# Loads, first products and first-pair preparation reordered around the attention loop of a hybrid decoder step

**Profiler page.** How to read it: one execution, slowest core, us unless ns; L and a number is a source line. 1 busy time by engine, 2 the same in 40 slices (tenths; PEclk the granted TensorE clock), 3 DMA queues, 4 the chain that set the end, 5 groups by cost and what they waited for, 6 DMA issues and landing times.

```text
span 1502.6 us, 28088 instructions
## 1 busy us (share of the span) xinstructions
PE 1372.8 (91%) x12232; PEld 1280.4 (85%) x12232; DVE 911.8 (61%) x1201; ACT 594.0 (40%) x814; POOL 291.3 (19%) x296
## 2 busy tenths in 40 slices
PE   4799999876788888899988999999999999999996
PEld 1599999754677777599768999999999999999996
DVE  2742333468567776832679878777787765443455
ACT  3311221275565543422354434434344334333332
POOL 0000000000021222112615333323333210020123
PEclk7899999898899999999999999999999999999998
DMA  9432111154100002220212222112221147755361
GB/s 344 137 103 71 54 46 43 54 190 168 58 3 4 3 7 65 81 118 38 109 62 70 85 85 85 60 68 85 85 85 61 67 155 252 253 164 178 130 217 66
DMA packets 60345, 150.62 MB, mean 100 GB/s; under 512 B 7144, under 2 KB 29176, under 8 KB 59312
## 3 DMA queue, kind: packets, MB, share of 16 engines
q1 hardware_dynamic: 60224, 148.84, 28.4%
HBM read 124.19 MB, written 23.02 MB: 98 GB/s over the span
## 4 chain that ended last, share of the span: by engine, by line
PE 78%; DVE 13%; ACT 4%; issue 2%; DMA 2%; SPq 1%; DVEq 0%; ACTq 0%
PE ps L1221 18%; PE ps L711 18%; PE ps L1300 17%; PE ps L1231 10%; PE ps L816 4%; DMA raw<-ada 2%; PE ps L1155 2%; PE ps L1124 1%; PE ps L758 1%; PE ps L692 1%; PE ps L773 1%; DVE S L2172 1%; DVE mx L2174 1%; PE ps L1176 1%; PE ps L787 1%
## 5 line engine op out<-in xcount | busy, mean ns | idle before, releaser
L711 PE MATMUL ps<-XS,spl 128*128 128x344 f32 x1872 | 297.0, 321 | 7.2 <-DVE XS L2112 7.2
L711 PEld LDWEIGHTS ps<-XS,spl 128*128 128x128 f32 x1872 | 295.9, 189 | 7.9 <-issue 7.1
L1300 PE MATMUL ps<-XS,OPS 128*128 128x344 f32 x1056 | 169.0, 320 | 0.0
L1300 PEld LDWEIGHTS ps<-XS,OPS 128*128 128x128 f32 x1056 | 166.7, 188 | 0.7 <-DVE XS L2643 0.3
L1221 PE MATMUL ps<-XT,OPS 128*128 128x344 f32 x960 | 160.7, 319 | 0.0
L1231 PE MATMUL ps<-XS,OPS 128*128 128x344 f32 x960 | 158.4, 320 | 0.0
L1231 PEld LDWEIGHTS ps<-XS,OPS 128*128 128x128 f32 x960 | 153.2, 188 | 0.0
L1221 PEld LDWEIGHTS ps<-XT,OPS 128*128 128x128 f32 x960 | 152.7, 188 | 0.2 <-DVE OPS L2610 0.2
L1221 PE MATMUL ps<-XS,OPS 128*128 128x344 f32 x720 | 122.0, 323 | 5.1 <-DVE OPS L2610 5.1
L2105 DVE TENSOR_TENSOR spl<-raw,spl 128x1024 fp32r<-128x1024 f32 x26 | 31.8, 1225 | 154.2 <-ACT spl L1351 154.2
L1221 PEld LDWEIGHTS ps<-XS,OPS 128*128 128x128 f32 x720 | 116.3, 190 | 5.4 <-DVE OPS L2610 5.4
(11 more groups left out here) (373 smaller groups left out, 2256.8 us busy)
## 6 DMA issues: line engine op xcount, KB each, us to landing
raw<-ada SPq DMA_DIRECT2D x48, 512.0 KB, 5.2
raw<-up SPq DMA_DIRECT2D x34, 512.0 KB, 4.3
g_dram<-Z SPq DMA_DIRECT2D x22, 516.0 KB, 6.0
WR<-down SPq DMA_DIRECT2D x22, 512.0 KB, 4.9
WR<-down SPq DMA_DIRECT2D x11, 1024.0 KB, 4.8
raw<-w_in SPq DMA_DIRECT2D x20, 512.0 KB, 3.5
XF<-g_dram SPq DMA_DIRECT2D x28, 344.0 KB, 6.0
GR<-g_dram SPq DMA_DIRECT2D x16, 344.0 KB, 4.4
```

The costliest lines, as they stand in the source:

```text
L711: mm = nc.tensor.matmul(ps[:, 3 * bank_set + t, 0:SL], w[:, a, k * P:(k + 1) * P], x[:, k, b, t * SL:(t + 1) * SL], start=(k == order[0] a ...
L1300: mm = nc.tensor.matmul(ps[:, BANKS[x], 0:SL], w, v, start=(p == 0 and f == 0 and term == 0), stop=(p == PAIRS - 1 and f == 1 and term == 2))
```

**Timings so far.**

| what | value |
|---|---|
| time, median of 3 runs | 1513.2 us (1510.78 to 1514.26) |
| profiled execution, its own time | 1504.39 us |
| span of the profiled execution | 1502.6 us |
| mean granted TensorE clock | 0.966 |
| PE busy | 1372.8 us, 91% |
| DVE busy | 911.8 us, 61% |
| ACT busy | 594.0 us, 40% |
| chain that ended last, PE | 78% |
| chain that ended last, DVE | 13% |
| data moved in the first of 40 slices (37.6 us each) | 344 GB/s |

**Reference program.**

```
mod  = silu(c) @ w_ada + b_ada                      # shift, scale, gate, twice
h    = rmsnorm(x) * (1 + sc1) + sh1
proj = h @ w_in                                      # 20 tiles of 128 columns
p_rwkv, q, k, v = split(proj)
y_rwkv = rwkv7(p_rwkv)                               # 8 heads, taken as 4 pairs
y_swa  = sink_attention(rope(q), rope(k), v)         # window 128, sinks; samples use a cache
x = x + g1 * rmsnorm(concat(y_rwkv, y_swa) @ w_out)
x = x + g2 * rmsnorm(conv_ffn(rmsnorm(x) * (1 + sc2) + sh2))
# rwkv7: decay and rate from low-rank products, keys normalised per head, bonus = sum(r*k*r_k) * v
```

**Modification.** Constants that are not used early (`shift_st`, `low16`, `lora`, `g_up`) and the rotary table are loaded later, behind the first projection weights. The first two projection products are interleaved by slice of the input, the third one's weights get a split buffer of their own, and the two first weights' low parts are made between the first slices of the input. The first scores stand ahead of the transposes of the cache rows. In the attention loop the bonus goes from iteration 5 to 6, and VectorE's and ScalarE's pieces with it; on VectorE `kf` goes from 2 to 3, `kk` from 4 to 5, `alpha` from 5 to 6, `kappa` and `beta` from 6 to 7, and the bonus behind the first normalisation.

```diff
+        (spl_third,), _ = place([("spl_third", [P, 2, D], F32R)], PT0 + 4 * 4 * PW)
...
+        def split_of(n):
+            return spl_third[:] if n == 2 else spl[:, n % 2]
...
-            for i, (dst, src) in enumerate([(cst, "consts"), (low16, "low16"), (par, "params"), (shift_st, "shift_st"),
-                                            (lora, "lora"), (g_up, "g_up")]):
-                dma(dst[:], io[src], consts_in)
+            dma(cst[:], io["consts"], consts_in)
+            dma(par[:], io["params"], consts_in)
             for i in range(4):
                 dma(xT[:, 2 * i:2 * i + 2], io["xT"][:, 2 * i:2 * i + 2], x_in[i])
-            dma(rope, io["rope"], s("rope_in"))
...
             tiles("ada", 4, ADA_A, ada_used)
             for n in range(4):
                 load(io["w_in"][n], n, ada_used, ADA_A - 3 + n)
+                if n == 2:
+                    dma(rope, io["rope"], s("rope_in"))
+            for dst, src in ((shift_st, "shift_st"), (low16, "low16"), (lora, "lora"), (g_up, "g_up")):
+                dma(dst[:], io[src], s("late_in"))
...
-            for n in range(PC):
+            def product_row(n, k):
+
+                for term, (a, b) in enumerate(((0, 0), (0, 1), (1, 0))):
+                    for t in range(3):
+                        mm = nc.tensor.matmul(ps[:, 3 * n + t, 0:SL], spl[:, n, a, k * P:(k + 1) * P], XS[:, k, b, THIRDS[t]],
+                                              start=(k == 0 and term == 0), stop=(k == KD - 1 and term == 2))
+                return mm
+
+            for k in range(KD):
+                pe.wait_ge(h_lo, k + 1)
+                for n in range(2):
+                    if k == 0:
+                        pe.wait_ge(w_lo, n + 1)
+                    mm = product_row(n, k)
+                    if k == KD - 1:
+                        mm.then_inc(proj_ready, 1)
+            for n in range(2, PC):
                 pe.wait_ge(w_lo, n + 1)
-                if n >= 2:
-                    pe.wait_ge(proj_out, n - 1)
-                product(n % 2, spl[:, n % 2], XS[:], (lambda k: (h_lo, k + 1)) if n == 0 else None).then_inc(proj_ready, 1)
-
+                pe.wait_ge(proj_out, n - 1)
+                product(n % 2, split_of(n), XS[:]).then_inc(proj_ready, 1)
...
             pe.wait_ge(proj_out, PC)
-            pe.wait_ge(s("v_turned"), 2)
-            for i, c in enumerate((18, 19)):
-                mm = nc.tensor.transpose(ps[0:NS, 6, i * P:(i + 1) * P], PT[:, c, PO + T:PW], ident)
-            mm.then_inc(s("kvrow_turned"), 1)
...
-            FIRST = {1: ("decay", "sig_decay"), 2: ("rate", "sig_rate"), 3: ("norm", "k_floor"), 5: ("bonus", "bonus")}
+            FIRST = {1: ("decay", "sig_decay"), 2: ("rate", "sig_rate"), 3: ("norm", "k_floor"), 6: ("bonus", "bonus")}
...
             scores(0)
+            pe.wait_ge(s("v_turned"), 2)
+            for i, c in enumerate((18, 19)):
+                mm = nc.tensor.transpose(ps[0:NS, 6, i * P:(i + 1) * P], PT[:, c, PO + T:PW], ident)
+            mm.then_inc(s("kvrow_turned"), 1)
             scores(1)
...
+            act.wait_ge(raw_in[2], (ADA_A // 4 + 1) * 16)
+            nc.scalar.activation(spl_third[:, 0], raw[:, 2], ACT.Copy).then_inc(w_hi, 1)
             for n in range(PC):
-                if n + 2 < PC:
+                if 1 <= n < PC - 2:
...
-                     4: [("root", 2), ("expr", 2)], 5: [("exps", 2)]}
+                     4: [("root", 2), ("expr", 2)], 6: [("exps", 2)]}
...
-            for n in range(2):
-                dve.wait_ge(w_hi, n + 1)
-                w_low(n, n).then_inc(w_lo, 1)
...
             for k in range(KD):
                 nc.vector.tensor_scalar(xT[:, k, 0:T], xT[:, k, 0:T], gs1[:, k, 0:1], mod[:, k, 0:1],
                                         ALU.mult, ALU.add).then_inc(h_ready, 1)
+                if k < 2:
+                    dve.wait_ge(w_hi, k + 1)
+                    w_low(k, k).then_inc(w_lo, 1)
                 if k >= 1:
                     low(k - 1)
...
-                if n + 2 < PC:
+                if n == 0:
+                    dve.wait_ge(w_hi, 3)
+                    nc.vector.tensor_tensor(spl_third[:, 1], raw[:, 2], spl_third[:, 0].bitcast(F32), ALU.subtract).then_inc(w_lo, 1)
+                    dve.wait_ge(s("late_in"), 16 * 4)
+                elif n + 2 < PC:
...
-            FIRST = {1: ["scan"], 2: ["kf"], 3: ["rkk"], 4: ["kk"], 5: ["alpha"], 6: ["kappa", "beta"], 7: ["ends"]}
+            FIRST = {1: ["scan"], 3: ["kf", "rkk"], 5: ["kk"], 6: ["alpha"], 7: ["kappa", "beta", "ends"]}
...
-                if i == 5:
+                normalise(2 * i)
+                if i == 6:
                     piece_of("bonus", 0, 0)
-                normalise(2 * i)
```

More of the change, by code:

```diff
@@ L721, in _ @@
                 if g == 1:
-                    pe.wait_ge(consts_in, 16 * 6)
+                    pe.wait_ge(consts_in, 16 * 2)
                     pe.wait_ge(sq_used, KD)
@@ L730, in _ @@
             ada_turn(ADA_A // 4 - 1, 0, ADA_A * 9 - 36)
-            for n in range(PC):
+            def product_row(n, k):
[13 more added lines that the diff above has]
+            for n in range(2, PC):
                 pe.wait_ge(w_lo, n + 1)
-                if n >= 2:
-                    pe.wait_ge(proj_out, n - 1)
-                product(n % 2, spl[:, n % 2], XS[:], (lambda k: (h_lo, k + 1)) if n == 0 else None).then_inc(proj_ready, 1)
+                pe.wait_ge(proj_out, n - 1)
+                product(n % 2, split_of(n), XS[:]).then_inc(proj_ready, 1)
+            pe.wait_ge(s("late_in"), 16 * 4)
             pe.wait_ge(s("rotated"), 5)
@@ L2073, in _ @@
             nc.vector.memset(eps[:, 1:2], GN_EPS).then_inc(zeros_set, 1)
-            dve.wait_ge(consts_in, 16 * 6)
+            dve.wait_ge(consts_in, 16 * 2)
             for k in range(KD):
@@ L2123, in _ @@
             dve.wait_ge(h_lo, KD)
-            nc.vector.memset(PT[:, :, 0:PO], 0.0).then_inc(mod_ready, 1)
-            dve.wait_ge(mod_ready, 1)
             def rotate(c, n):
@@ L2147, in _ @@
                 dve.wait_ge(proj_out, n + 1)
+                if n == 2:
+                    nc.vector.memset(PT[:, :, 0:PO], 0.0).then_inc(mod_ready, 1)
+                    dve.wait_ge(mod_ready, 1)
                 if c in ROTATED:
```

**Outcome.** Run time went down by 1.3%.

| | kernel before | changed kernel |
|---|---|---|
| time, median | 1513.2 us (1510.78 to 1514.26) | 1491.56 us (1489.42 to 1495.9) |
| profiled execution, its own time | 1504.39 us | 1491.56 us |
| its span | 1502.6 us | 1489.6 us |
| mean granted TensorE clock | 0.966 | 0.969 |
| PE busy | 1372.8 us | 1374.9 us |

The ratio is 0.9865, 95% interval 0.9825 to 0.9904: 21.6 us off the median. Two later, larger samples of the kernel before have medians of 1511.76 us (25 executions) and 1509.42 (13); against these the changed kernel takes 20.2 and 17.9 us less. The two spans differ by 13.0 us only. So the two traces must be read stage by stage, and a difference of 8 us between them needs an explanation of its own.

A forecast was written before the change was run, and what follows sets the result against it. The prediction took TensorE, 91% busy and holding 78% of the chain of waits, to bound the kernel. Its terms 4.5 + 1.5 + 3.5 + 8.5 + 2 made 20 us off 1513.2, giving 1493 us, range 1486 to 1503.

The forecast's parts named there:

- three places ahead of the recurrence: Start, start of attention and attention loop, where TensorE is not streaming, all before 400 us; together 20 us less.
- the loop's tables: Attention loop: the 22.0 us iteration falls to about 9, the following one with the bonus grows 4 to 5; net minus 8.5.
- late loads: Start: 0.71 MB of constants and the 1.06 MB rotary table leave the modulation tiles' way, 5.1 us, counted as 4.5.
- first scores ahead: Start of attention: scores ahead of the cache rows' transposes take 3.5 us off VectorE's 3.69 us wait.
- interleaving: First projection product: two products interleaved fill the gaps left by VectorE's pacing, 1.5 us.
- The rate piece: Attention loop: VectorE's earlier 11.02 us block on the rate goes, worth about 2 us, since ScalarE held TensorE there too.
- Behind the loop everything is as before: Behind the attention loop: nothing changes, so the 20 us gained before it should stay.
- The forecast's way to a slower end: Behind the loop: TensorE with fewer pauses granted 2% less clock over 1110 us, plus 22 us, giving 1515; slower 0.03.

**Why the prediction was right.**

It forecast 1493 us as a sum of 20 us in three places ahead of the recurrence. The measured time is 1491.56, 21.6 less than before, and the parts, each put into the kernel before alone, come to 11.1 (the loop's tables) + 6.3 (late loads) + 2.6 (first scores ahead) + 0.5 (interleaving) = 20.5 us; the first two are resolved, the last two are not. (The parts were measured against the larger samples of the kernel before, against which the changed kernel takes 20.2 and 17.9 us less.)

That the total came so close is in part luck, since the errors of its terms cancel. Between the first traces of both kernels the recurrence starts 20.9 us earlier, made up thus: 6.9 before the attention loop (forecast 6.0), 3.8 from the scores (3.5), minus 2.6 in iteration 1 for a wait that the forecast lacked, 4.1 in iteration 3 (2), 7.0 in iterations 4 to 6 (8.5), and 1.8 in the rest of the loop, of which 1.6 in iteration 2, where the granted clock was 1.00 for 0.88.

**Main cause: the loop's tables.** In the attention loop several engines take turns, and pieces of work for the recurrence are spread over its iterations by tables. In the kernel before, VectorE took the piece `kk`, which needs a root that ScalarE makes at the end of iteration 4, into that same iteration and stood 4.41 us; another piece, the bonus, followed ahead of the normalisation of iteration 5, so that iteration took 22.0 us where an undisturbed one takes 8.7. With the tables and the bonus's place alone changed it took 9.4 us and the kernel 1500.68 us for 1511.76. The prediction said about 9 for this iteration: right. It said 4 to 5 for the bonus in the next: 5.8 in the changed kernel, 7.1 with the tables alone. So this term, forecast at 8.5, is 7.0 over iterations 4 to 6 in the changed kernel (39.3 to 32.3 us), and 5.6 with the tables alone, where iteration 6 ran at a granted clock of 0.74 (0.88 in the changed kernel): the mechanism was right, the term 1.5 too large. How much of it is `kk`'s and how much the bonus's place was not tried; they were moved together.

**The rate piece, forecast at 2 us.** The piece `kf`, which takes the rate that ScalarE makes, had blocked VectorE for 11.02 us at the end of iteration 2. Moved on by one iteration it waits for nothing, and iteration 3 fell from 17.7 to 13.6 us: 4.1, and the same 4.1 with the tables alone. The forecast was half of that; part of the gain is TensorE's clock, granted at 0.90 in that iteration before and at 1.00 after, which the sum left out. With the tables unmoved the same iteration took 20.4 us at 0.75 in two other traces, of the late loads alone and of the interleaving alone, so the term has no fixed size.

**Late loads, forecast at 4.5 us.** The mechanism was right: transfers that are not needed early stood in front of the modulation tiles. With these loads alone moved the kernel took 1505.48 us for 1511.76, 6.3 less (1.8 to 9.4, going by the interval). The first tile behind the inputs reached TensorE at 22.48 us and the first product started at 51.51; in four traces with an unchanged start the tile came at 26.27 to 27.21 and the product at 54.52 to 55.93, so they gained 3.8 to 4.7 and 3.0 to 4.4 us. The prediction divided 1.77 MB by 344 GB/s, the mean of a slice of 37.6 us, and got 5.1. In the stretch in which TensorE waits, from 8.00 to 27.21 us, the transfers ran at 413 GB/s, at which these bytes take 4.3, and that fits better. The Trainium skill states in "DMA: Bandwidth & Descriptors", section "Two DMAs through the same engine are not ordered", that descriptors of one queue on one engine start in order; the trace agrees as far as it goes, the first tile reaching TensorE 3.8 to 4.7 us earlier where the bytes taken out from ahead of it are worth 4.3.

**Interleaving, forecast at 1.5 us.** The prediction took all the excess of the first 54 matmuls (10.94 us, against 8.6 when streaming) for gaps in VectorE's delivery, which a second product would fill. The gaps were there, a slice every 1.87 us for 1.4 us of matmuls. What the sum left out is the clock: after 7.07 us without work TensorE was granted 0.58 of its clock in the first 5 us of the products, and 0.67 after the change, and with the gaps filled this loss is paid. The first two products together take 24.44 us in the changed kernel, against 22.9 when streaming. All twenty are 1.0 us shorter there, and 0.6 with the interleaving alone, where the kernel took 1508.92 us for 1509.42. The low parts of the weights, now made between the slices, belong to this part too: in the changed kernel the first product starts at 49.99, 1.5 us earlier than with the late loads alone.

**First scores ahead, forecast at 3.5 us.** The prediction took VectorE's wait of 3.69 us for the first scores off the whole. The wait went, and counted from the end of the projection products the first mask came 3.8 us earlier with this part alone. The step that failed is that this gain stays: the modulation tiles of iteration 1 were requested at 299.49, behind the gather of the cache, and TensorE, now early, waited for them; iteration 1 took 14.5 us for 12.5, the recurrence started only 1.3 us earlier, and the kernel took 1509.17 us for 1511.76, not resolved. With those requests moved ahead of the gather in the changed kernel the wait disappeared, but the kernel took 1490.52 us for 1491.56, again not resolved.

**"Behind the loop everything is as before."** Right, though the first two traces seem to say otherwise: the recurrence took 261.9 us in the changed kernel and 254.1 in the kernel before. The unchanged kernel, profiled again, took 262.1, with 37.7 us of it idle on TensorE as in the changed kernel. Its 38 later executions lay between 1502.86 and 1517.55 us, and the first profiled one, at 1504.39, would be among the shortest of them. The forecast's way to a slower end, 2% less clock over the stages behind the loop, did not come about: of the 1101 us behind the loop the last 839 ran at 0.99 in both kernels and took 838.6 and 838.8 us, and the recurrence loses to the clock in the unchanged kernel too.

**What to carry to other kernels.**

In a loop where several engines take turns, a piece belongs in the iteration after the one that makes its input, and behind the work that the other engines wait for. Here the iteration that held two pieces in the wrong place fell by 12.6 us, though the profile shows a wait of 4.4; 5.8 to 7.1 us came back in the next iteration, with the bonus. Who makes an engine early should look at what it will need next and in which queue that stands. And before a difference between two profiles is explained, the same kernel should be profiled twice: a stage in which TensorE pauses often can differ by more than a part of the change is worth, here by 8.0 us.

**What the runs showed of the hardware.**

TensorE's granted clock in a stage of many short products is not a property of the program. With the same 4886 matmuls the recurrence took 254.1 us at 0.96 and 262.1 at 0.94 in two executions of one kernel, and 264.4 at 0.93 at most in eight traces, while TensorE's idle time in it stayed between 36.8 and 37.7 us; the stage behind it, where TensorE is busy for 97% of the time, stayed within 0.9 us. Why the clock was lower in one execution than in another wasn't tried.
